# Mean first and value slots of two samples' pages; ScalarE multiplies a late convolution tap of three tiles, VectorE adds them at once

**Profiler page.** One profiled execution on the slowest core, in us unless ns is written; L12 is line 12 of the kernel. 1 busy time (PEld: TensorE's weight loads), 2 busy tenths in 40 slices (PEclk: granted clock), 3 DMA queues, 4 the chain that ended last, 5 costly groups with the idle time before them and its releaser, 6 DMA issues.

```text
span 1511.1 us, 22202 instructions
## 1 busy us (share of the span) xinstructions
PE 1424.3 (94%) x6871; PEld 667.0 (44%) x6872; DVE 628.8 (42%) x1379; ACT 283.1 (19%) x702; POOL 183.2 (12%) x205
## 2 busy tenths in 40 slices
PE   8988898987899899999999999999999999999996
PEld 6776786334775333333333333333333333333333
DVE  0498998897324332332322323233232232323224
ACT  1102011433201312111211211121121121112111
POOL 1345520000000000100100110000010011001000
PEclk9999999787999899999999999999999999999998
DMA  8799996695930899999999999889999999999843
GB/s 275 233 360 379 378 309 240 234 394 203 349 120 33 338 366 418 418 417 418 417 418 417 418 417 417 335 349 418 419 417 418 417 418 417 417 418 418 353 205 140
DMA packets 148145, 526.78 MB, mean 349 GB/s; under 512 B 21317, under 2 KB 62846, under 8 KB 115323
## 3 DMA queue, kind: packets, MB, share of 16 engines
q1 hardware_dynamic: 112300, 389.69, 66.1%
q0 software_dynamic: 34816, 134.23, 22.4%
q10 hardware_dynamic: 991, 2.40, 0.4%
HBM read 522.83 MB, written 4.40 MB: 349 GB/s over the span
## 4 chain that ended last, share of the span: by engine, by line
DMA 43%; PE 42%; DVE 4%; DVEq 4%; SPq 3%; issue 2%; ACT 1%; POOL 0%; POOLq 0%; ACTq 0%
DMA ring<-in_w_down 26%; DMA ring<-in_w_gate_up 13%; PE pb L895 12%; PE pb L540 9%; PE pb L915 8%; DVEq L1367 3%; PE pb L844 2%; DMA ring<-in_cache_v 2%; PE pb L636 2%; PE pb L878 1%; SPq L268 1%; SPq L266 1%; PE pb L750 1%; DVE S_smp L1361 1%; PE pb L903 1%
## 5 line engine op out<-in xcount | busy, mean ns | idle before, releaser
L895 PE MATMUL pb<-ring,v_nat 128*64 128x512 f32 x2176 | 511.3, 601 | 10.8 <-DMA ring<-in_w_gate_up 9.4
L895 PEld LDWEIGHTS pb<-ring,v_nat 128*64 128x64 f32 x2176 | 144.0, 137 | 276.6 <-issue 256.3
L915 PE MATMUL pb<-ring,proj 128*64 128x512 f32 x1088 | 251.0, 597 | 12.9 <-DMA ring<-in_w_down 12.0
L540 PE MATMUL pb<-xT,ring 128*128 128x264 f32 x1024 | 244.2, 402 | 12.9 <-DMA ring<-in_w_in 11.7
L540 PEld LDWEIGHTS pb<-xT,ring 128*128 128x128 f32 x1024 | 202.4, 199 | 52.9 <-issue 14.5
L493 POOL DMA_DIRECT2D ring<-in_w_down x128 | 91.9, 718 | 1021.9 <-PE pb L915 858.8
L1072 ACT COPY v_nat<-pb 128x512 f32<-128x512 f32 (+1 forms) x108 | 63.0, 586 | 643.0 <-PE pb L844 338.9
L915 PEld LDWEIGHTS pb<-ring,proj 128*64 128x64 f32 x1088 | 73.1, 136 | 159.9 <-issue 130.1
L1747 DVE TENSOR_TENSOR xT<-xT,pb 128x264 f32<-128x264 f32 x256 | 92.7, 424 | 92.9 <-PE pb L878 92.9
L1704 DVE COPY v_nat<-pb 128x512 f32<-128x512 f32 x34 | 23.5, 692 | 192.1 <-PE pb L895 192.1
L844 PE MATMUL pb<-proj,v_nat 128*64 128x512 f32 x408 | 94.7, 597 | 0.7 <-DVE v_nat L1642 0.7
(11 more groups left out here) (297 smaller groups left out, 959.9 us busy)
## 6 DMA issues: line engine op xcount, KB each, us to landing
ring<-in_w_gate_up SPq DMA_DIRECT2D x256, 1024.0 KB, 16.1
ring<-in_w_down POOLq DMA_DIRECT2D x128, 1024.0 KB, 16.3
ring<-in_cache_k SPq DMA_DIRECT2D x64, 512.0 KB, 6.2
ring<-in_cache_v SPq DMA_DIRECT2D x64, 512.0 KB, 8.5
ring<-in_w_in SPq DMA_DIRECT2D x28, 1024.0 KB, 8.8
ring<-q_scratch SPq DMA_DIRECT2D x8, 512.0 KB, 8.1
ring<-in_w_attn_proj SPq DMA_DIRECT2D x4, 1024.0 KB, 12.4
ring<-in_w_out SPq DMA_DIRECT2D x4, 1024.0 KB, 11.6
```

Source lines behind the costliest of these rows:

```text
L540: last = mm(pb[m % 2][:, 0:TOK], w[:, k, (m % 2) * P:(m % 2 + 1) * P], src[:, k, :], start=(k == 0), stop=(k == KT - 1))
L895: last = mm(pb[b][half * CAP:(half + 1) * CAP, :], lhs, ring[:, place, c0:c0 + 512], start=c == 0, stop=c == KT - 1)
L915: last = mm(pb[b][half * CAP:(half + 1) * CAP, :], act_buf[:, 2 * k + t, :], ring[:, place + k, c0:c0 + 512], start=k == 0 and t == 0, sto ...
```

**Timings so far.**

| what | value |
| --- | --- |
| time, median of three runs (lowest, highest) | 1513.37 us (1513.0, 1515.65) |
| profiled execution's own time, its span | 1512.65 us, 1511.1 us |
| TensorE busy, share of the span | 1424.3 us, 94% |
| VectorE busy | 628.8 us, 42% |
| ScalarE busy | 283.1 us, 19% |
| memory traffic over the span | 349 GB/s |
| chain that ended last, DMA and TensorE | 43% and 42% |

**Computes.**

```python
def trunk_layer(xp, xs, ...):
    qp, kp, vp, lfp, up, gap, gcp = in_projection(xp, w_in, b_forget)
    att_p = forgetting_attention_prompt(qp, kp, vp, lfp)
    conv_p, conv_state_p = conv_branch(up, zeros, conv_w, conv_b, conv_norm_g, conv_norm_b)
    mix_p = merge_branches(att_p, conv_p, gap, gcp, w_attn_proj, w_conv_proj, w_out)
    ...
    att_s = forgetting_attention_sample(qs, ks, vs, lfs, cache_k, cache_v, cache_logf, page_table)
    ...
# conv_branch: GLU -> causal depthwise conv (width 31) -> LayerNorm over channels -> swish
# merge_branches: (sigmoid(g_attn) * a @ w_attn_proj + sigmoid(g_conv) * c @ w_conv_proj) @ w_out
# then LayerNorm, a router that picks 4 of 32 experts, the experts, LayerNorm
```

**Change tried.**

- A ring place of values now holds the same page of two samples, not two pages of one sample. TensorE waits for two places ahead of each half of a step and gives them back after that half.
- The scores of heads 2 and 3 and their statistics and exponentials move ahead of the loop; the first two channel tiles' last convolution rounds and the sum of the samples' exponentials come behind them.
- In 13 of the 32 convolution rounds of the loop ScalarE multiplies the late tap of the three tiles into one of two buffers, and VectorE adds all three with one instruction.
- After the loop the sum over channels of the convolution's output goes ahead of the attention projection, the sum of squares behind its second tile; VectorE's normalisation steps go ahead of the gates accordingly.
- The loads of the output projection alternate with those of the convolution's projection; the first expert's first four chunks come behind both.

```diff
@@ -150,6 +150,10 @@
 
         own_heads = proj[:, 2 * CH:2 * CH + D]
         LATE = (W + 1) // 2
+        cw_cols = cw[:, :, :].rearrange("p k w -> p (k w)")
+        ASSISTED = [(2 + n // 16 * 3, n % 16) for n in range(4, 30) if n % 4 < 2 and n != 16]
+        tap_rows = [a[:, 0:3 * SEQ].rearrange("p (a n) -> p a n", n=SEQ) for a in (lf_cols, la_cols)]
+        late_all = proj[:, 2 * CH + D:2 * CH + D + 3 * SEQ].rearrange("p (a n) -> p a n", n=SEQ)
         late_sums = [proj[:, 2 * CH + D + a * SEQ:2 * CH + D + a * SEQ + SEQ - LATE] for a in range(3)]
 
         h_nat = proj[:, 0:3 * D].rearrange("p (t d) -> p t d", d=D)
@@ -331,8 +335,16 @@
 
             def load_values(i):
 
-                for a in range(4):
-                    load_pages(vpages, 2 * a + i // 4, i % 4, 4 + 4 * (i % 2) + a, i // 2 + (0 if i % 2 else K_USES))
+                for j in range(4):
+                    buf = 4 + 4 * (i % 2) + j
+                    sp.wait_ge(free[buf], i // 2 + (0 if i % 2 else K_USES) + 1)
+                    for side in range(2):
+                        s, g = 2 * (2 * (j % 2) + side) + i // 4, 2 * (i % 4) + j // 2
+                        pid = sp.value_load(page_ids[0:1, s * NPG + g:s * NPG + g + 1], min_val=0,
+                                            max_val=cache_k.shape[1] - 1)
+                        sp.dma_start(ring[:, buf, side * D:(side + 1) * D],
+                                     vpages[bass.ds(pid, 1), :, :].rearrange("o p n -> (o p) n"))\
+                            .then_inc(full[buf], 16)
 
             load_values(0)
             sp.wait_ge(sem["scores_done"], NS)
@@ -370,12 +382,17 @@
             sp.dma_start(bd_nat, b_down[0, :, :]).then_inc(sem["late_loaded"], 16)
             for line, par in ((ln_g, ln2_g), (ln_b, ln2_b)):
                 sp.dma_start(line, row(par)).then_inc(sem["ln2_loaded"], 16)
-            for c in range(4):
+            def load_out(c):
                 sp.wait_ge(free[4 + c], K_USES + V_USES + 1)
                 sp.dma_start(ring[:, 4 + c, :].rearrange("p (k n) -> p k n", k=KT),
                              proj_w[2][:, :, 256 * c:256 * (c + 1)]).then_inc(full[4 + c], 16)
+
+            load_out(0)
             for c in range(4):
                 load_w(proj_w[1][:, :, 256 * c:256 * (c + 1)], SEC + 1, c)
+                if c < 3:
+                    load_out(c + 1)
+            for c in range(4):
                 sp.wait_ge(free[8 + c], V_USES + 1)
                 load_chunk(gate_up(0, c), 8 + c)
             for c in range(4):
@@ -626,17 +643,17 @@
                 group, slots = i // 4, 4 + 4 * (i % 2)
                 if i % 4 == 0 and not odd and group:
                     pe.wait_ge(sem["own_masked"], group)
-                if not odd:
-                    for a in range(4):
-                        pe.wait_ge(full[slots + a], 32 * (i // 2 + 1) + (0 if i % 2 else 32 * K_USES))
+                for j in range(2 * odd, 2 * odd + 2):
+                    pe.wait_ge(full[slots + j], 32 * (i // 2 + 1) + (0 if i % 2 else 32 * K_USES))
                 g = 2 * (i % 4) + odd
                 for half in range(2):
                     for a in range(4):
-                        v = ring[:, slots + a, odd * D + half * 512:odd * D + (half + 1) * 512]
+                        c0 = a % 2 * D + half * 512
+                        v = ring[:, slots + 2 * odd + a // 2, c0:c0 + 512]
                         last = mm(pb[5 + half][32 * a:32 * a + 32, :], S_smp[:, g, 32 * a:32 * a + 32], v,
                                   start=g == 0, stop=False)
-                        if odd and half:
-                            last.then_inc(free[slots + a], 1)
+                        if a % 2 and half:
+                            last.then_inc(free[slots + 2 * odd + a // 2], 1)
                 if g == NPG - 1:
                     for half in range(2):
                         for a in range(4):
@@ -691,9 +708,10 @@
             pe.wait_ge(sem["proj_used"], 2 + 8 * SEC)
             pe.wait_ge(sem["forget_rows"], 1)
             scores(0)
+            scores(1)
             pe.wait_ge(sem["sample_exps"], 1)
             for i in range(NS):
-                if i + 1 < NS:
+                if 0 < i < NS - 1:
                     scores(i + 1)
                 values(i, 0)
                 turn_probs(i)
@@ -713,21 +731,19 @@
             mm(pb[0][:, 0:SH], onesm, part, start=True, stop=True).then_inc(sem["peak_moved"], 1)
             turn_own_heads(1)
 
-            pe.wait_ge(sem["att_done"], 1)
-            pe.wait_ge(sem["smp_out"], 3)
-            project(attT, SEC, sem["gated"], 0, range(0, 5))
-
             pe.wait_ge(sem["conv_done"], 3)
             for k in range(KT):
                 last = mm(pb[6][:, 0:TOK], onesm, y_conv[:, k, :], start=(k == 0), stop=(k == KT - 1))
             last.then_inc(sem["moments_mm"], 1)
-            project(attT, SEC, sem["gated"], 0, range(5, 7))
+            pe.wait_ge(sem["att_done"], 1)
+            pe.wait_ge(sem["smp_out"], 3)
+            project(attT, SEC, sem["gated"], 0, range(0, 2))
 
             pe.wait_ge(sem["norm_helped"], 1)
             for k in range(KT):
                 last = mm(pb[7][:, 0:TOK], onesm, squares[:, k, :], start=(k == 0), stop=(k == KT - 1))
             last.then_inc(sem["moments_mm"], 1)
-            project(attT, SEC, sem["gated"], 0, range(7, 8))
+            project(attT, SEC, sem["gated"], 0, range(2, 8))
 
             pe.wait_ge(sem["late_loaded"], 16 * LATE_LOADS)
             for a in range(4):
@@ -1178,15 +1194,33 @@
                     act.wait_ge(sem["turned_mm"], i * 2 + (hh + 1))
                     copy(probsT[:, hh, :], pb[2 + hh][:, 0:3 * P]).then_inc(sem["probsT_copied"], 1)
 
+            def products(n):
+
+                if n >= 2:
+                    act.wait_ge(sem["taps_added"], n - 1)
+                tile, d = ASSISTED[n]
+                width = SEQ - LATE - d
+                for a in range(3):
+                    w_l = (tile + a) * W + (W - 1) - LATE - d
+                    last = copy(tap_rows[n % 2][:, a, 0:width], u_val[:, tile + a, 0:width],
+                                cw_cols[:, w_l:w_l + 1])
+                last.then_inc(sem["tap_products"], 1)
+
             exps(0)
             for i in range(NS):
+                if i == 0:
+                    exps(1)
                 divide(i)
                 copy_probs(i)
-                if i + 1 < NS:
+                if 0 < i < NS - 1:
                     exps(i + 1)
                 act.wait_ge(sem["prompt_read"], i + 1)
                 copy(attT[:, i, 0:SEQ], pb[4][:, 0:SEQ]).then_inc(sem["oT_copied"], 1)
+                for n, (tile, d) in enumerate(ASSISTED):
+                    if (16 * (tile // 5) + d) // 4 == i + 1:
+                        products(n)
             act.drain().then_inc(sem["att_done"], 1)
+            act.wait_ge(sem["taps_added"], len(ASSISTED))
             for j, dst in enumerate((uout_p, uout_s)):
                 act.wait_ge(sem["uout_turned"], j + 1)
                 for half in range(2):
@@ -1422,12 +1456,17 @@
                         else:
                             acc = proj[:, bass.ds(u0 + (CH + d), SEQ - d)]
                             stt(acc, proj[:, bass.ds(u0, SEQ - d)], w_d, acc, ALU.mult, ALU.add)
-                        if LATE + d < W:
+                        if LATE + d < W and (tile, d) not in ASSISTED:
                             w_l, n = cwf[:, bass.ds(w0 - LATE - d, 1)], SEQ - LATE - d
                             if d == 0:
                                 ts(late, proj[:, bass.ds(u0, n)], w_l, None, ALU.mult)
                             else:
                                 stt(late[:, d:], proj[:, bass.ds(u0, n)], w_l, late[:, d:], ALU.mult, ALU.add)
+                    if (tile, d) in ASSISTED:
+                        n = ASSISTED.index((tile, d))
+                        dve.wait_ge(sem["tap_products"], n + 1)
+                        late = late_all[:, :, d:SEQ - LATE]
+                        tt(late, late, tap_rows[n % 2][:, :, 0:SEQ - LATE - d], ALU.add).then_inc(sem["taps_added"], 1)
                     fence()
 
             def conv_end(tile, n_tiles):
@@ -1457,11 +1496,6 @@
             dve.wait_ge(sem["peak_moved"], 2)
             tt(S_smp[:, :, :], S_smp[:, :, :], pb[3][:, 0:SH].unsqueeze(1).to_broadcast([P, NPG + 1, SH]),
                ALU.subtract).then_inc(sem["peak_steps"], 1)
-            conv_rounds(0, 2, range(12, 16))
-            conv_end(0, 2)
-            dve.wait_ge(sem["sample_exps"], 1)
-            v.tensor_reduce(part, S_smp[:, :, :].rearrange("p g n -> p n g"), X, ALU.add)\
-                .then_inc(sem["peak_steps"], 1)
 
 
             def keep_samples(group):
@@ -1500,15 +1534,30 @@
                 if d == 15:
                     conv_end(tile, 3)
 
-            statistics(0)
-            done = 0
-            for i in range(NS):
+            def reciprocals(i):
+
```

(41 more changed lines are left out.)

**Estimate beforehand.** VectorE was taken to bound the loop, with value loads close, and TensorE the chain behind it. Savings of 4 us (loop), 5 us (behind it) and 2 us (convolution's projection) made 11 us: 1502.5 us, between 1497 and 1508.5.

**Effect.** About level: a run takes 0.32% less time than it did.

The changed kernel takes 1508.99 us (median of 13 runs), the kernel before 1513.37 us: 4.4 us less, ratio 0.9968 with a 95% interval of 0.9961 to 0.9975. The profiled execution has a span of 1507.4 us.

A forecast was written before the change was run, and what follows sets the result against it.

The forecast's parts named there:

- the turned heads: Behind the loop: samples' attention output turned by 16 matmuls ahead of the attention projection; the prediction names no term for it.
- the first sum: Behind the loop, now ahead of the attention projection: one of two sums on TensorE, each put at 3.56 us.
- The loop: VectorE sets the pace and its convolution ends the loop; all terms there together were to save 4 us.
- The shared taps: VectorE in 13 loop rounds: 17.7 us of late taps go, 11.4 us of adds come; 4 us of the 6 counted.
- The wait for the early scores: Statistics moved ahead of the loop: VectorE waits some 2 us for the first scores, a loss.
- the state's transposes: Loop's end: transposes and copies no longer stand between VectorE's end and the projection, 2 us more saved.
- Behind the loop: From attention projection to convolution's projection: about 40 us in the new order instead of 44.4, 5 us saved.
- stall for the router's constants: Behind the loop: the constants now follow the last gate and add about 3 us.
- The convolution's projection: Without the gap its 128 matmuls keep nearer to 0.223 us each than its 31.52 us, 2 us saved.
- The experts: Expert stage: starts earlier by the whole sum, 11 us, as its loads wait for TensorE.
- The way to a slower kernel: VectorE waits for ScalarE's products, about 1 us in each of 13 rounds: 1518 us; chance of slower 0.05.

**Why the prediction was wrong.**

The change was forecast to bring 11 us (1502.5 us, 1497 to 1508.5) and brought 4.4 us. The direction was right; the sum was not, and the main cause is TensorE's clock behind the loop: the change lets TensorE finish its part of the loop early, it then waits 3.3 us for VectorE's last mask, and works on at a granted clock of 0.57. With that gap alone filled by seven constant products the kernel took 1502.56 instead of 1508.99 us, 6.4 us less, with the clock at 1.00. The ratios to the kernel before, 0.9924 (0.9909 to 0.9939) and 0.9968 (0.9961 to 0.9975), are clear of each other.

The kernel before lost about as much to the clock, at other places. The first 80 matmuls of its attention projection took 20.84 us and its convolution's projection 31.52 us, with 0.71 and 0.70 granted in the first 10 us of each. At 0.223 us a matmul, as at 1.00, they would take 17.8 and 28.55 us: an estimate of 6.0 us lost. In the changed kernel the turned heads, the first sum and the convolution's projection took 3.58, 6.02 and 30.24 us, with the gap filled 1.68, 3.67 and 28.55 us: 5.9 us lost. So the change did not add this loss but moved it, from matmuls of the attention projection, which the forecast priced at up to 0.26 us each, to the turned heads and the first sum, which it priced at full speed. Whether the kernel before would gain as much from such products, no run shows.

**The loop, forecast 4 us, measured 1.2.** This step failed, in three terms. The shared taps were put at 4 us. VectorE's busy time in the loop did fall by 4.1 us, but the loop from its first round to the last mask became only 2.9 us shorter; with all taps back on VectorE it took 94.96 us, as in the kernel before (94.85). The wait for the early scores was put at 2 us of loss. From the samples' subtraction to the first round it became 2.7 us longer, with 6.1 us of waiting, since TensorE made most of those scores at a granted clock of 0.52; over the five profiles of kernels with the same instructions there it was 0.8 to 2.7 us longer. So the last mask ended where it had, at 366.34 and 366.35 us. With VectorE's rounds moved ahead of the statistics that stretch fell from 21.15 to 16.45 us, and the time by 1.4 us, which is within the intervals. And 2 us were to come from the state's transposes being done before the loop ends. They were done before, but that is what left TensorE without work: the turned heads began 2 us earlier than in the kernel before and took 3.58 instead of 1.70 us, so that the work behind them started 3.6 instead of 4.7 us after the mask, 1.1 us saved.

**Behind the loop, forecast 5 us, measured 3.3.** From the first matmul behind the turned heads to the convolution's projection it is 41.2 us, before 44.4 us. The mechanism was right: 128 matmuls of the attention projection take 7.12 and 21.37 us, 28.5 us, the normalisation lies under six of its tiles, and about 3 us of stall for the router's constants remain. The term that was mis-sized is the first sum: 6.02 us at the lower clock, not 3.56. With the old order put back behind the loop the kernel took 1512.62 us, no measurable gain, so the gain in time depends on this step.

**The convolution's projection, forecast 2 us, measured 1.3.** It took 30.24 instead of 31.52 us. With the gap at the loop's end filled it took 28.55 us.

**The experts, forecast to start earlier by the whole sum.** They did: the first long wait for weights came 5.6 us earlier, the sum of the three measured terms being 5.8 us. From that wait to the end it was 901.5 us before and 903.4 us after. Over all eight profiled kernels (for the one whose first such wait came an expert earlier, from its second wait on) it was 901.0 to 903.4 us, the three kernels that got there at 606.5 us or later having the lowest lengths. Why an earlier start gives back up to 2 us is left open. Some of an earlier start can also go ahead of that wait: with the rounds moved ahead and the gap filled, the experts' first 24 matmuls began 2.0 us earlier than with the gap filled alone, but took 8.17 instead of 6.65 us, at a granted clock of 0.65 instead of 0.81.

That the kernel with the gap filled lands on the forecast's 1502.5 us is in part luck. Its profile gains 1.6 us up to the last mask, where 2 were forecast, and 11.2 us from there to the end of the convolution's projection, where 9 were; 1.9 us of the sum are given back later.

**The way to a slower kernel**, VectorE waiting for ScalarE's products, did not happen: VectorE shows no idle time before its 13 adds.

The Trainium skill, page "TensorE: Matmul & The Clock Gate", section "What's actually happening", says that "the default state is throttled, and activity releases the throttle". The trace agrees at the loop's end, where the clock was 0.57 behind the gap and 1.00 with the gap filled. The same section names the lower level the idle one; ahead of the loop the measurement differs, since TensorE was busy for all of 9.15 us there, with 0.52 granted, and the measurement decides.

**What to carry to other kernels.**

Where a change lets TensorE finish a stage early and wait for another engine, price the matmuls behind the wait at the lower clock, and look at the granted clock of just that stretch, before the change and after; seven products of constants in the gap were worth 6.4 us here, more than the 4.4 us of the whole change. Where an engine's own queue ends a stage, count the waits that its new order brings beside the instructions that it saves. A wait that comes in early in a stage and a saving later in it can cancel, as the 2.7 and 2.9 us did here, and the end time shows neither.

**What the runs showed that was not expected.**

- TensorE fell to the lower clock while it was busy. From 258.25 to 267.40 us of the changed kernel it was busy for all 9.15 us, with score matmuls that use 16 or 64 of the 128 rows, and 0.52 was granted. Its last idle time before was 0.75 us, up to 256.49 us, and the first scores behind that, up to 258.20 us, still had 1.00, as had the projection's matmuls on 128 rows before them (249.79 to 255.70 us). What made the clock fall there, no run shows.
- With TensorE kept busy at the loop's end, work 40 us later was shorter too: the convolution's projection has the same wait of 2.24 us ahead of it in the changed kernel and with seven fillers, and took 30.24 us in the one (granted 0.94 from 411 to 441 us) and 28.55 us in the other (1.00). It took 28.55 us in all three profiles with fillers and 30.24 us in all three with the new order and none.
